# Expert gather and scatter as plain four-byte matmuls instead of two rounded parts, in a two-layer hybrid backbone with 64 experts

## The chip, the cores and the metric

The kernel runs on one core of a Trainium2 chip. A core has a tensor engine for matmuls (PE, whose weight loads are shown as PEld), a vector engine (DVE), a scalar engine (ACT), a general engine (POOL) and a sync engine (SP) that here only issues loads. Data lies in SBUF; matmuls write PSUM, eight banks of 512 four-byte numbers for each of 128 partitions. Sixteen DMA engines bring the weights from HBM. The metric is the time of one execution on the device in microseconds (us), lower being better.

## The reference

Two layers over 128 context tokens ("prompt") and 128 latent tokens ("sample"), width 1024, everything in float32. Each layer has four parallel mixers and then a mixture of experts, which is the part that matters here:

```python
def moe_ffn(h, w_router, b_router, w_gate, w_up, w_down, ws_gate, ws_up, ws_down):
    scores = jax.nn.sigmoid(jnp.einsum('btd,de->bte', h, w_router).astype(jnp.float32))
    _, idx = lax.top_k(scores + b_router.astype(jnp.float32), TOP_K)      # 6 of 64
    sel = jnp.take_along_axis(scores, idx, axis=-1)
    wts = ROUTE_SCALE * sel / jnp.sum(sel, axis=-1, keepdims=True)
    gate = jnp.sum(jax.nn.one_hot(idx, N_EXPERTS, dtype=jnp.float32) * wts[..., None], axis=-2).astype(h.dtype)
    hid = (jax.nn.silu(jnp.einsum('btd,edf->btef', h, w_gate))
           * jnp.einsum('btd,edf->btef', h, w_up) * gate[..., None])
    routed = jnp.einsum('btef,efd->btd', hid, w_down)
    shared = jnp.einsum('btf,fd->btd', jax.nn.silu(h @ ws_gate) * (h @ ws_up), ws_down)
    return routed + shared
```

Every expert has 3 MB of weights (gate and up 1024x256 each, down 256x1024), so a layer reads 192 MB for its 64 experts. The two groups share all weights, so the 256 tokens go through the experts together.

## The kernel before, in words

Weights pass through a ring of eight slots of 1 MB (`ring`, line 230). SP issues the loads in a fixed order (`load`, line 494, issue at line 503), two loads of half a slot each. The load of a slot waits until PE has finished with what the slot held before (`unit_used`, counted up by `used`).

Experts are worked through in 22 units a layer (`plan`, line 76). A unit fills the 128 rows of PE's output with the tokens of one, two or four experts, with 128, 64 or 32 places each. The order of units is the string in `plan`: F and M have two experts, S four, B one; G marks a half of the shared expert's first matmuls, D its down projection. PE's work for a unit (`unit`, line 1171) is, in this order:

1. The gate and up weights against the gathered tokens, in two halves of the contraction (line 1186). Each half frees its slots at its end: one slot per expert.
2. One fill of the gather for a later pair of units (line 1197), and the scatter of the unit before (line 1199), except after a shared half, which has done it.
3. Transposes of the hidden values and of the weighted selection (line 1207), and a second fill (line 1210).
4. The down weights (line 1219), in two column halves; a slot per expert is freed at the end.

The gather (`gather`, line 1069) brings tokens to places. A fill makes two blocks of 128 features: the tokens' normalised rows h, turned so that tokens are partitions, are the stationary operand, and a matrix of zeros and ones (`sel01`) is the moving one, 256 columns. A block needs both token groups. The rows h come out of PSUM in two parts: `h_hi`, rounded to a shorter four-byte format by ACT's copy (line 1451), and `h_lo`, the rounded rest, made by DVE in four splits of two instructions (`split`, line 1782). Each block is then four matmuls, hi and lo of each group. Before the first unit of a layer four fills are made at once (lines 1091 to 1097), and the first split stands on DVE ahead of the places of the first two units (line 1818); the other three come behind them.

The scatter (`scatter`, line 1077) adds a unit's output back to the tokens. The down matmuls leave it in PSUM banks 6 and 7, by halves. ACT writes a half, times the gate of its place (`gslot`), rounded into `y_hi` (line 1492), then DVE writes the rest into `y_lo` (line 1902), then the other half in the same way. The scatter multiplies eight blocks of each part with `slotT`, a matrix of zeros and ones from DVE (line 1890): 16 matmuls of 256 columns.

The shared halves (`shared`, line 1150) use weights that lie outside the ring, so they free no slot; each has a scatter in it.

Of the kernel before, what the change touches and what calls it, by code (L numbers as in the profile page):

```python
# [218 lines left out]
def build(nc, a, out):  # L219

    ctx = ExitStack()
    with ctx:
# [8 lines left out]
        F32R = mybir.dt.float32r  # L231
# [117 lines left out]
        sel01 = sb("sel01", [P, 2, NG, 2 * P], F32R)  # L349
        selw = sb("selw", [P, 2, NG, 2 * P])  # L350
        slotT = sb("slotT", [P, TT], F32R)
# [3 lines left out]
        y_hi = sb("y_hi", [P, D], F32R)  # L355
        y_lo = sb("y_lo", [P, D], F32R)

# [11 lines left out]
        with ExitStack() as slots:  # L369
            h_hi, h_lo = (slots.enter_context(nc.sbuf_tensor(n, [P, NG, D], F32R)) for n in ("h_hi", "h_lo"))  # L370
            hslots = slots.enter_context(nc.sbuf_tensor("hslots", [P, 2, KB, TT], F32))
# [33 lines left out]
        class Chain:  # L405
# [9 lines left out]
            def link(self, eng, ins):  # L415
# [28 lines left out]
                h_turned=1, hhi_done=1, h_split=4,  # L444
# [3 lines left out]
                y_half=NU, yhi_done=2 * NU, y_ready=2 * NU, shared_up=NG, moe_added=1,  # L448
# [201 lines left out]
        def _(pe):  # L650
# [25 lines left out]
            for l in range(DEPTH):  # L676
# [392 lines left out]
                def gather(buf, i, bank):  # L1069

                    for b in (2 * i, 2 * i + 1):
                        o = ps[:, bank, (b % 2) * 256:(b % 2 + 1) * 256]
                        for n, (part, g) in enumerate(((h_hi, 0), (h_lo, 0), (h_hi, 1), (h_lo, 1))):
                            m = mm(o, part[:, g, b * P:(b + 1) * P], sel01[:, buf, g, :], start=(n == 0), stop=(n == 3))  # L1074
                    m.then_inc(S["gathered"][0], 1)

                def scatter(u, last=False):

                    for h in range(BH):
                        wait(pe, "y_ready", l, 2 * u + h + 1)  # L1080
                        if u == 0 and h == 0:
                            wait(pe, "h_split", l, 4)
                        for b in range(h * BL, (h + 1) * BL):
                            for part in (y_hi, y_lo):
                                m = mm(ps[:, b // 2, (b % 2) * TT:(b % 2 + 1) * TT], y_block(part, b), slotT[:],  # L1085
                                       start=(u == 0 and part is y_hi and b % 2 == 0), stop=False, skip_group_check=True)
# [5 lines left out]
                wait(pe, "hhi_done", l, 1)  # L1092
                for i in range(4):
                    wait(pe, "h_split", l, i + 1)
# [19 lines left out]
                def visit(k):  # L1114

                    pe.wait_ge(V[l]["over_full"], 48 * k + 48)
                    wait(pe, "y_ready", l, 2 * NU)
# [141 lines left out]
        def _(act):  # L1259
# [18 lines left out]
            for l in range(DEPTH):  # L1278
# [172 lines left out]
                copy(h_hi[:].rearrange("p g n -> p (g n)"), ps[:, 0:4, :].rearrange("p b n -> p (b n)"), "hhi_done")  # L1451
# [17 lines left out]
                for t, (kind, u) in enumerate(x for x in STAGES if x[0] != "down"):  # L1469
# [17 lines left out]
                    for c in range(2):  # L1487
                        if c == 0:
                            wait(act, "y_half", l, u + 1)
                        else:  # L1490
# [460 lines left out]
```

## Time and profile before

| | |
|---|---|
| median of 3 runs | 1569.24 us (1562.07 to 1571.85) |
| profiled execution | 1567.68 us |
| its span, first to last instruction | 1565.9 us |
| PE busy | 1245.8 us (80%) |
| DVE busy, ACT busy | 380.9 us, 316.1 us |
| mean granted clock of PE | 0.883 of 2.4 GHz |
| DMA, mean over the span | 317 GB/s |

The profile is of one execution. A plain four-byte matmul stands in it as two rows, each with a weight load of its own; a matmul of the rounded format stands as one. The duration of a matmul's row reaches past the start of the next one, since matmuls are pipelined; how fast they follow one another is read from their starts, or from a stretch on the chain of waits. "Idle before" names what ended an engine's idle time ahead of an instruction.

### The profile page before, as it was taken

The numbers are of one execution on the slowest core, as the hardware profiler recorded it, in microseconds if no ns is written. First come the engines' busy times: TensorE is split into PE (matmuls) and PEld (weight loads), VectorE is DVE, ScalarE is ACT, GpSimd is POOL, SyncE is SP. The second block draws the span as 40 slices with busy tenths as digits, with TensorE's granted clock in tenths as the row PEclk, the third lists the DMA queues.
The fourth block names the chain that finished last, engine by engine and source line by source line (L and its number), as shares of the span: only waits on it lengthen the run. The fifth ranks groups of instructions, "written<-read, shape, count | busy, mean of one in ns | idle before, by whom it ended". The sixth has DMA issues, their size and how long they took to land.

```text
span 1565.9 us, 19555 instructions
## 1 busy us (share of the span) xinstructions
PE 1245.8 (80%) x7623; PEld 748.7 (48%) x7623; DVE 380.9 (24%) x760; ACT 316.1 (20%) x523; POOL 37.9 (2%) x71
## 2 busy tenths in 40 slices
PE   4899898787887778876858969978787877878575
PEld 2686668634433324343336848864343333434233
DVE  1114311522312222221221152253221221222123
ACT  1133320311211111110111251131111111211012
POOL 3000000200000000000000001000000000000000
PEclk8899789789989899898978986979999989989897
DMA  9847688499999999999992400239999999999992
GB/s 347 256 146 264 262 344 337 167 392 380 409 394 376 409 409 408 396 409 385 405 353 89 153 33 3 89 152 394 392 409 388 404 407 409 409 396 409 408 407 83
DMA packets 152334, 496.54 MB, mean 317 GB/s; under 512 B 16030, under 2 KB 36618, under 8 KB 151856
## 3 DMA queue, kind: packets, MB, share of 16 engines
q1 hardware_dynamic: 149712, 490.39, 81.1%
q0 software_dynamic: 2528, 4.88, 1.0%
q8 instruction: 62, 1.02, 0.3%
q14 instruction: 32, 0.26, 0.0%
HBM read 493.46 MB, written 1.74 MB: 316 GB/s over the span
## 4 chain that ended last, share of the span: by engine, by line
PE 51%; DMA 32%; SPq 8%; DVE 4%; ACT 3%; issue 2%; POOL 0%; DVEq 0%; POOLq 0%
DMA ring<-in_moe_w_up 21%; PE ps L1186 13%; DMA ring<-in_moe_w_down 8%; SPq L503 7%; PE ps L1219 7%; PE ps L757 5%; PE ps L1002 4%; PE ps L1074 3%; PE ps L942 3%; PE ps L764 3%; PE ps L709 2%; PE ps L1085 2%; PE ps L654 2%; DMA ring<-in_w_ada 1%; PE ps L1045 1%
## 5 line engine op out<-in xcount | busy, mean ns | idle before, releaser
L1186 PE MATMUL ps<-ring,hslots 128*32 128x512 f32 (+2 forms) x2048 | 381.9, 728 | 177.9 <-DMA ring<-in_moe_w_up 176.0
L1186 PEld LDWEIGHTS ps<-ring,hslots 128*32 128x32 f32 (+2 forms) x2048 | 113.1, 141 | 436.6 <-issue 433.6
L1219 PE MATMUL ps<-ring,hidT 128*32 128x512 f32 (+2 forms) x1024 | 168.2, 629 | 30.8 <-DMA ring<-in_moe_w_down 29.8
L1871 DVE TENSOR_TENSOR hid<-ps,silu_g 128x256 f32<-128x256 f32 x48 | 30.1, 627 | 516.8 <-ACT silu_g L1475 516.8
L1475 ACT ACTIVATE silu_g<-ps 128x256 f32<-128x256 f32 x48 | 18.4, 384 | 549.4 <-PE ps L1186 526.1
L1492 ACT ACTIVATE y_hi<-ps,gslot 128x512 fp32r<-128x512 f32 x88 | 102.2, 1162 | 122.5 <-PE ps L1219 122.5
L1902 DVE SCALAR_TENSOR_TENSOR y_lo<-ps,gslot,y_hi 128x512 fp32r<-128x512 f32 x88 | 97.4, 1110 | 113.8 <-ACT y_hi L1492 113.8
L1219 PEld LDWEIGHTS ps<-ring,hidT 128*32 128x32 f32 (+2 forms) x1024 | 50.3, 125 | 116.7 <-issue 110.7
L1074 PE MATMUL ps<-sel,h_hi 128*128 128x256 f32 x352 | 98.6, 312 | 1.2 <-DVE sel L1808 1.2
L1085 PE MATMUL ps<-slotT,y_hi 128*128 128x256 f32 x352 | 89.0, 291 | 2.0 <-DVE y_lo L1902 2.0
L1074 PE MATMUL ps<-sel,h_lo 128*128 128x256 f32 x352 | 89.6, 287 | 0.0
L757 PE MATMUL ps<-HX,ring 128*128 128x256 f32 x320 | 75.2, 398 | 14.6 <-ACT krT L1282 14.6
L1074 PEld LDWEIGHTS ps<-sel,h_hi 128*128 128x128 f32 x352 | 68.9, 196 | 36.1 <-issue 33.0
L1085 PE MATMUL ps<-slotT,y_lo 128*128 128x256 f32 x352 | 86.1, 283 | 0.0
L757 PEld LDWEIGHTS ps<-HX,ring 128*128 128x128 f32 x320 | 63.9, 201 | 25.5 <-issue 16.1
L1085 PEld LDWEIGHTS ps<-slotT,y_hi 128*128 128x128 f32 x352 | 67.0, 190 | 6.0 <-issue 3.2
L1074 PEld LDWEIGHTS ps<-sel,h_lo 128*128 128x128 f32 x352 | 69.0, 196 | 0.5 <-issue 0.5
L1085 PEld LDWEIGHTS ps<-slotT,y_lo 128*128 128x128 f32 x352 | 67.1, 191 | 1.4 <-issue 1.4
L709 PE MATMUL ps<-ring,scond 128*32 128x256 f32 x768 | 54.0, 434 | 10.6 <-DMA ring<-in_w_ada 10.1
L1002 PE MATMUL ps<-OT,ring 128*128 128x256 f32 x256 | 60.9, 401 | 1.5 <-DMA ring<-in_w_out 1.5
L1002 PEld LDWEIGHTS ps<-OT,ring 128*128 128x128 f32 x256 | 60.4, 329 | 3.3 <-DMA ring<-in_w_out 2.0
L1890 DVE TENSOR_SCALAR slotT<-ps 128x256 fp32r<-128x256 f32 x44 | 18.7, 424 | 129.0 <-ACT hslots L1455 121.6
(325 smaller groups left out, 1166.4 us busy)
## 6 DMA issues: line engine op xcount, KB each, us to landing
ring<-in_moe_w_gate SPq DMA_DIRECT2D x256, 512.0 KB, 9.1
ring<-in_moe_w_up SPq DMA_DIRECT2D x256, 512.0 KB, 10.6
ring<-in_moe_w_down SPq DMA_DIRECT2D x256, 512.0 KB, 8.8
ring<-in_w_ada SPq DMA_DIRECT2D x96, 512.0 KB, 10.1
ring<-in_w_in SPq DMA_DIRECT2D x36, 512.0 KB, 7.6
ring<-in_w_out SPq DMA_DIRECT2D x16, 512.0 KB, 8.4
shw<-in_sh_w_gate SPq DMA_DIRECT2D x2, 1024.0 KB, 7.6
shw<-in_sh_w_up SPq DMA_DIRECT2D x2, 1024.0 KB, 9.7
```

The source lines that it names most:

```text
L503: sp.dma_start(dst, src).then_inc(s, 16)
L709: m = mm(o, scond[:, b, :], cols[:, :, 2 * (c % 2):2 * (c % 2) + 2], start=(b == 0), stop=(b == KB - 1))
L757: m = mm(ps[:, bank, h * TT:(h + 1) * TT], lhs(h, b), hT[:, b, :], start=(b == 0), stop=(b == KB - 1))
L764: m = mm(ps[:, bank, g * 256:(g + 1) * 256], hT[:, b, g * T:(g + 1) * T], w[:, b, :], start=(b == 0), stop=(b == KB - 1))
L942: m = mm(ps[0:w, 6 - 2 * r + n // 4, (n % 4) * T + j * CK:(n % 4) * T + (j + 1) * CK], Kt[64 * r:64 * r + 64, j, n, 0:w], Qt[64 * r:64 * r ...
L1002: m = mm(ps[:, OUT_BANK[j], h * TT:(h + 1) * TT], block(w[:, i], 2 * j + h), OT[:, OUT_ORDER[2 * k + i], :], start=(k == 0 and h == 0 and ...
L1074: m = mm(o, part[:, g, b * P:(b + 1) * P], sel01[:, buf, g, :], start=(n == 0), stop=(n == 3))
L1085: m = mm(ps[:, b // 2, (b % 2) * TT:(b % 2 + 1) * TT], y_block(part, b), slotT[:], start=(u == 0 and part is y_hi and b % 2 == 0), stop=Fa ...
L1186: m = mm(ps[s * e:s * e + s, 5, :], hslots[:, buf, 4 * h + b, at + s * e:at + s * e + s], w[:, :, b, :], start=(h == 0 and b == 0), stop=( ...
L1219: m = mm(ps[s * e:s * e + s, 6 + c, :], hidT[:, f, s * e:s * e + s], w[:, f, c * 512:(c + 1) * 512], start=(f == 0), stop=(f == 1))
L1492: fn(y_half(y_hi, c), down_half(c), ACT.Copy, scale=gslot[:, 0:1])\
L1902: v.scalar_tensor_tensor(y_half(y_lo, c), down_half(c), gslot[:, 0:1], y_half(y_hi, c).bitcast(F32), ALU.mult, ALU.subtract).then_inc(S["y ...
```

## The change

The rounded parts go. `htok` holds h once, plain: ACT copies the prompt's half (signal `h_prompt`), DVE the sample's (`h_sample`), side by side. A block of a fill is two plain matmuls instead of four rounded ones. `ytok` holds a unit's output once: ACT writes the first half (`y_first`), DVE the second (`y_second`), each waiting for its own column half of the down matmuls. A scatter is eight plain matmuls instead of 16 rounded ones. `sel01` and `slotT` become plain four-byte matrices.

```diff
@@ gather, scatter and the start of the stage on PE
-                        for n, (part, g) in enumerate(((h_hi, 0), (h_lo, 0), (h_hi, 1), (h_lo, 1))):
-                            m = mm(o, part[:, g, b * P:(b + 1) * P], sel01[:, buf, g, :], start=(n == 0), stop=(n == 3))
+                        for g in range(NG):
+                            m = mm(o, htok[:, g, b * P:(b + 1) * P], sel01[:, buf, g, :], start=(g == 0), stop=(g == 1))
...
-                        wait(pe, "y_ready", l, 2 * u + h + 1)
-                        if u == 0 and h == 0:
-                            wait(pe, "h_split", l, 4)
+                        wait(pe, ("y_first", "y_second")[h], l, u + 1)
                         for b in range(h * BL, (h + 1) * BL):
-                            for part in (y_hi, y_lo):
-                                m = mm(ps[:, b // 2, (b % 2) * TT:(b % 2 + 1) * TT], y_block(part, b), slotT[:],
-                                       start=(u == 0 and part is y_hi and b % 2 == 0), stop=False, skip_group_check=True)
+                            m = mm(ps[:, b // 2, (b % 2) * TT:(b % 2 + 1) * TT], y_block(ytok, b), slotT[:],
+                                   start=(u == 0 and b % 2 == 0), stop=False, skip_group_check=True)
...
-                wait(pe, "hhi_done", l, 1)
+                wait(pe, "h_prompt", l, 1)
+                wait(pe, "h_sample", l, 1)
                 for i in range(4):
-                    wait(pe, "h_split", l, i + 1)
@@ ACT
-                copy(h_hi[:].rearrange("p g n -> p (g n)"), ps[:, 0:4, :].rearrange("p b n -> p (b n)"), "hhi_done")
+                copy(htok[:, 0], ps[:, 0:2, :].rearrange("p b n -> p (b n)"), "h_prompt")
...
-                    for c in range(2):
-                        if c == 0:
-                            wait(act, "y_half", l, u + 1)
-                        else:
-                            unit_done(act, l, unit_of(u, "down", 0, n - 1))
-                        fn(y_half(y_hi, c), down_half(c), ACT.Copy, scale=gslot[:, 0:1])\
-                            .then_inc(S["yhi_done"][0], 1)
+                    wait(act, "y_half", l, u + 1)
+                    fn(y_half(ytok, 0), down_half(0), ACT.Copy, scale=gslot[:, 0:1]).then_inc(S["y_first"][0], 1)
@@ DVE
-                wait(dve, "hhi_done", l, 1)
-                def split(i):
-                    c = slice(i * 256, (i + 1) * 256)
-                    for g in range(NG):
-                        x = v.tensor_tensor(h_lo[:, g, c], ps[:, 2 * g + i // 2, (i % 2) * 256:(i % 2 + 1) * 256],
-                                            h_hi[:, g, c].bitcast(F32), ALU.subtract)
-                    sig(x, "h_split")
-                split(0)
+                wait(dve, "h_turned", l, 1)
+                sig(v.tensor_copy(htok[:, 1], ps[:, 2:4, :].rearrange("p b n -> p (b n)")), "h_sample")
...
-                for i in range(1, 4):
-                    split(i)
...
-                    for c in range(2):
-                        wait(dve, "yhi_done", l, 2 * u + c + 1)
-                        v.scalar_tensor_tensor(y_half(y_lo, c), down_half(c), gslot[:, 0:1], y_half(y_hi, c).bitcast(F32),
-                                               ALU.mult, ALU.subtract).then_inc(S["y_ready"][0], 1)
+                    wait(dve, "slotT_ready", l, u + 1)
+                    unit_done(dve, l, unit_of(u, "down", 0, WORK[u][1] - 1))
+                    v.tensor_scalar(y_half(ytok, 1), down_half(1), gslot[:, 0:1], None, ALU.mult).then_inc(S["y_second"][0], 1)
```

What stands on the engines changes at three places. On DVE at the head of a layer's experts, from the last of the gates' arithmetic (`rg`) to the permutation's key, before (`h_lo` is the rounded rest, `sel` the matrix of zeros and ones):

```order
L1778 TENSOR_SCALAR rg<-sg,cnt 128x64 x2
L1786 TENSOR_TENSOR h_lo<-ps,h_hi 128x256 x2
L1792 SCALAR_TENSOR_TENSOR rg<-ps,sel 128x2x64
L1794 TENSOR_SCALAR rg<-rg 128x2x64
L1808 TENSOR_TENSOR sel<-rg,cst 128x2x128 x2
L1786 TENSOR_TENSOR h_lo<-ps,h_hi 128x256 x6
L1825 SCALAR_TENSOR_TENSOR key<-ps,cst 128x64
```

and after, on the same engine at the same place:

```order
L1769 TENSOR_SCALAR rg<-sg,cnt 128x64 x2
L1772 COPY htok<-ps 128x1024
L1774 SCALAR_TENSOR_TENSOR rg<-ps,sel 128x2x64
L1776 TENSOR_SCALAR rg<-rg 128x2x64
L1790 TENSOR_TENSOR sel<-rg,cst 128x2x128 x2
L1804 SCALAR_TENSOR_TENSOR key<-ps,cst 128x64
```

One copy stands where the first split stood, ahead of the matrices that the first gather needs, and the other splits are gone.

On PE after the change the second unit and the start of the third read like this, from the second unit's gate and up weights (line 1182 now) to the third's fill (before, each x4 of `htok` is eight matmuls of `h_hi` and `h_lo` in turn, and the x8 of `ytok` are 16 of `y_hi` and `y_lo`):

```order
L1182 MATMUL ps<-ring,hslots 64x512 x16
L1072 MATMUL ps<-sel,htok 128x256 x4
L1080 MATMUL ps<-slotT,ytok 128x256 x8
L652 MATMUL ps<-cst,hid 128x128 x2
L652 MATMUL ps<-cst,selw 128x128 x2
L1072 MATMUL ps<-sel,htok 128x256 x4
L1215 MATMUL ps<-ring,hidT 64x512 x8
L1182 MATMUL ps<-ring,hslots 32x512 x32
L1072 MATMUL ps<-sel,htok 128x256 x4
```

The fills and the scatter keep their places between the weights; only their number and kind differ.

## Rows read from the trace of the kernel before

**Rows 1.** The page: the chain that ended last, shares of the span by engine.

```profile
PE 51%; DMA 32%; SPq 8%; DVE 4%; ACT 3%; issue 2%; POOL 0%; DVEq 0%; POOLq 0%
```

**Rows 2.** Busy time by stretch: length, PE, PEld, DVE, ACT, POOL, clock, DMA share, GB/s.

```profile
306.00:806.00 500.00, 394.06 (x2363) 187.34 (x2363) 109.46 (x184) 83.30 (x115) 4.37 (x9) 0.89 1.01 395
1046.00:1540.00 494.00, 388.17 (x2371) 186.81 (x2370) 110.00 (x184) 84.82 (x117) 0.00 (x0) 0.91 0.99 391
```

**Rows 3.** The same view, four pieces of the first layer's expert stage.

```profile
315.00:330.00 15.00, 14.85 (x83) 7.39 (x83) 5.03 (x8) 3.69 (x5) 0.00 (x0) 1.00 0.99 370
375.00:390.00 15.00, 7.88 (x60) 4.02 (x64) 3.39 (x8) 1.36 (x3) 0.00 (x0) 0.86 0.94 350
405.00:420.00 15.00, 14.76 (x83) 7.43 (x83) 4.02 (x6) 3.69 (x5) 0.00 (x0) 1.00 1.03 410
465.00:480.00 15.00, 12.63 (x103) 6.60 (x102) 1.94 (x3) 1.53 (x4) 0.00 (x0) 1.00 0.90 328
```

**Rows 4.** The chain in order of time: start us, us, what (rows of it).

```profile
86.91 6.91 PE ps L764 x32
...
299.79 5.86 PE ps L1074 x32
...
328.61 1.91 PE ps L1085 x16
...
337.42 8.73 DMA ring<-in_moe_w_up
```

**Rows 5.** Groups by line and shape: busy us, mean ns | idle before, releaser.

```profile
L1492 ACT ACTIVATE y_hi<-ps,gslot 128x512 fp32r<-128x512 f32 x88 | 102.2, 1162 | 122.5 <-PE ps L1219 122.5
L1074 PE MATMUL ps<-sel,h_hi 128*128 128x256 f32 x352 | 98.6, 312 | 1.2 <-DVE sel L1808 1.2
L1902 DVE SCALAR_TENSOR_TENSOR y_lo<-ps,gslot,y_hi 128x512 fp32r<-128x512 f32 x88 | 97.4, 1110 | 113.8 <-ACT y_hi L1492 113.8
...
L1857 DVE COPY hslots<-ps 128x512 f32<-128x512 f32 x40 | 27.6, 691 | 1.5
```

**Rows 6.** Timeline of PE, a two-expert unit's halves: start us, us, instructions [idle before].

```profile
411.71 3.60 PE L1186 MATMUL ps<-ring,hslots 128*64 128x512 f32 x16
415.56 3.65 PE L1186 MATMUL ps<-ring,hslots 128*64 128x512 f32 x16 [0.24 <-DMA ring<-in_moe_w_up]
```

**Rows 7.** Timeline of DVE and PE at the head of the first layer's experts.

```profile
297.74 0.75 DVE L1786 TENSOR_TENSOR h_lo<-ps,h_hi 128x256 fp32r<-128x256 f32 x2
...
303.59 0.41 PE L1074 MATMUL ps<-sel,h_lo 128*128 128x256 f32 x1
303.80 0.32 PE L1074 MATMUL ps<-sel,h_hi 128*128 128x256 f32 x1
...
304.07 0.28 PE L1074 MATMUL ps<-sel,h_hi 128*128 128x256 f32 x1
304.19 0.28 PE L1074 MATMUL ps<-sel,h_lo 128*128 128x256 f32 x1
```

**Rows 8.** Timeline of PE around shared halves, and two waits for down weights.

```profile
346.28 6.28 PE L1186 MATMUL ps<-ring,hslots 128*32 128x512 f32 x32 [7.23 <-DMA ring<-in_moe_w_up]
...
361.50 7.13 PE L1157 MATMUL ps<-shw,HX 128*128 128x512 f32 x16
...
371.24 3.64 PE L1186 MATMUL ps<-ring,hslots 128*32 128x512 f32 x32 [0.47 <-ACT over_hT L1478]
376.87 3.64 PE L1186 MATMUL ps<-ring,hslots 128*32 128x512 f32 x32 [1.99 <-DMA ring<-in_moe_w_up]
...
453.19 0.64 PE L1219 MATMUL ps<-ring,hidT 128*32 128x512 f32 x4 [2.64 <-DMA ring<-in_moe_w_down]
...
1192.38 1.06 PE L1219 MATMUL ps<-ring,hidT 128*32 128x512 f32 x8 [1.46 <-DMA ring<-in_moe_w_down]
```

**Rows 9.** Load issues by line: count, KB each, median us from issue to landing.

```profile
ring<-in_moe_w_up SPq DMA_DIRECT2D x256, 512.0 KB, 10.6
...
wq<-in_mla_w_q_up POOLq DMA_DIRECT2D x2, 384.0 KB, 5.8
```

More of the change, by code:

```diff
@@ L230, in build @@
         ring = sb("ring", [P, RING, UNIT])
-        F32R = mybir.dt.float32r
         cst = sb("cst", [P, CONST_W])
@@ L346, in build @@
         order = sb("order", [P, NE], I32)
-        sel01 = sb("sel01", [P, 2, NG, 2 * P], F32R)
+        sel01 = sb("sel01", [P, 2, NG, 2 * P])
         selw = sb("selw", [P, 2, NG, 2 * P])
-        slotT = sb("slotT", [P, TT], F32R)
+        slotT = sb("slotT", [P, TT])
         silu_g = sb("silu_g", [P, 512])
@@ L354, in build @@
         hidT = sb("hidT", [P, 2, P])
-        y_hi = sb("y_hi", [P, D], F32R)
-        y_lo = sb("y_lo", [P, D], F32R)
+        ytok = sb("ytok", [P, D])
         with ExitStack() as routing:
@@ L369, in build @@
         with ExitStack() as slots:
-            h_hi, h_lo = (slots.enter_context(nc.sbuf_tensor(n, [P, NG, D], F32R)) for n in ("h_hi", "h_lo"))
+            htok = slots.enter_context(nc.sbuf_tensor("htok", [P, NG, D], F32))
             hslots = slots.enter_context(nc.sbuf_tensor("hslots", [P, 2, KB, TT], F32))
@@ L443, in build @@
                 route_done=1, route_exp=1, mask_ready=1, ranks_done=2, gates_ready=1,
-                h_turned=1, hhi_done=1, h_split=4,
+                h_turned=1, h_prompt=1, h_sample=1,
                 perm_ready=1, rg_turned=1, rg_copied=1, rg_placed=1, order_ready=1,
@@ L447, in build @@
                 silu_done=NST, hid_ready=NST, turned=NST, hidT_copied=NST, slotT_ready=NU,
-                y_half=NU, yhi_done=2 * NU, y_ready=2 * NU, shared_up=NG, moe_added=1,
+                y_half=NU, y_first=NU, y_second=NU, shared_up=NG, moe_added=1,
                 over_marked=1, sums_done=2, over_counted=1, over_listed=1)
@@ L1116, in visit @@
                     pe.wait_ge(V[l]["over_full"], 48 * k + 48)
-                    wait(pe, "y_ready", l, 2 * NU)
+                    wait(pe, "y_first", l, NU)
+                    wait(pe, "y_second", l, NU)
                     def gate_up(g):
@@ L1815, in weights @@
                     v.tensor_tensor(selw[:, (u // 2) % 2, :, (u % 2) * P:(u % 2 + 1) * P].rearrange("p g (e s) -> p g e s", e=n),
-                                    cols(sel01).bitcast(F32), bc(1), ALU.mult).then_inc(S["sel_ready"][0], 1)
+                                    cols(sel01), bc(1), ALU.mult).then_inc(S["sel_ready"][0], 1)
                 for u in range(2):
                     places(u)
-                for i in range(1, 4):
-                    split(i)
                 wait(dve, "ranks_done", l, 2)
```

## The prediction, made before the changed kernel ran

> **What bounds the kernel now.** I read the chain of waits first. It is split between the tensor engine and the weight loads: PE 51%, DMA 32% [rows 1]. Then I cut the span at the two expert stages, since only the expert stage of each layer is changed. They take 500 and 494 us, and in both the DMA engines are busy throughout (share 1.01 and 0.99, 395 and 391 GB/s) while PE is busy for 394 and 388 us [rows 2]. So as an average DMA is the bound and PE has some 105 us to spare per layer. The reader should distrust that average: a steady piece of the stage moves 410 GB/s, but other pieces only 370, 350 and 328 [rows 3]. In those the load queue ran dry because PE had not given slots back in time, and there every microsecond that PE loses is a microsecond of the whole. At 410 GB/s one slot (1 MB) takes 2.56 us, so a unit of four experts (12 slots) takes 30.7 us of DMA, of two experts 15.4 and of one expert 7.7. PE's work per unit is the same for all three.
>
> **What one unit costs PE.** A gather fill is 8 matmuls of rounded parts, a scatter 16. On the chain the 16 of a scatter take 1.91 us, 0.119 us each [rows 4]. A plain four-byte matmul of the same shape, 128x128 by 256 columns, stands in the trace in the input projection: 16 of them (32 rows, two to a matmul) take 6.91 us, 0.432 us each [rows 4]. The change replaces two of the first by one of the second: 0.238 becomes 0.432, +0.194 us per pair. The gathers' matmuls of first parts alone are 352 [rows 5], each with one of a second part, and the scatters have as many, so there are 704 pairs. A fill goes from 0.95 to 1.73 us (+0.78), a scatter from 1.91 to 3.46 (+1.55). A unit with two fills and one scatter gets 3.1 us longer on PE. In a two-expert unit PE now needs nearly all of its 15.4 us: between the start of the first half of one unit's weights at 411.71 and the second half it waited only 0.24 us for a load [rows 6]. Its own work is about 15.05 us, and becomes 18.15, more than the DMA needs.
>
> **The sum, for one layer.** Whether the 3.1 us are hidden is asked at each place.
>
> Head, before the first unit. The ring is full and DMA idle, so this is on the path in full. On DVE the first split (0.75 us at 297.74 [rows 7]) gives way to one copy of 128x1024. A copy of 128x512 out of PSUM takes 0.69 us [rows 5], so the new one lies between that and 1.38; I take 1.2, +0.45 us before the slot matrices and so before the first gather. ACT's copy of the other group is half of what it was and was done before DVE came to it, so it costs nothing. The three later splits go; they lay beside the gathers, and what followed them, the permutation, is read by PE only after the gathers, so nothing is won. The 32 gather matmuls took 5.86 us [rows 4]. They begin at half the clock, 0.21 us apart (303.59 and 303.80), and are 0.12 us apart by 304.07 [rows 7], 256 columns at 1.2 and near 2.4 GHz. So 4.0 us ran at half the clock. The 16 plain ones need 6.9 us at the full clock and 13.8 at half. With the same 4.0 us at half (4.6 matmuls) and 11.4 at full it is 8.9, +3.05. Head: +3.5, bounds +1.5 (all at full) and +8.4 (all at half).
>
> First two units (two experts each). PE is never idle there and DMA already falls to 370 GB/s [rows 3]. The first unit has two fills and no scatter, +1.55, passed on in full because the queue is dry. The second adds 3.1, passed on when its down slots come free; the loads behind it were queued and took 8.73 us for the last (the piece at 337.42 [rows 4]). So between 1.55 and 4.65; I take the middle, 3.1.
>
> First shared half. From the four-expert half at 346.28 to the one at 376.87 PE has no DMA wait worth the name; the shared block at 361.50 lies in it and gives no slot back [rows 8]. When the half at 371.24 frees its four slots DMA has run dry: 350 GB/s between 375 and 390 is 2.2 us lost [rows 3]. In this stretch the change adds two fills, the unit's scatter and the scatter of the shared block: 1.55 + 1.55 + 1.55 = +4.65, in full.
>
> Second shared half. It runs dry too, 328 GB/s between 465 and 480 [rows 3]. Here a wait of 2.64 us for the down weights at 453.19 takes most of the unit's 3.1; 0.46 is left, and 1.55 of the shared block's scatter: +2.0. In the second layer that wait is 1.46 us [rows 8], so +3.2 there.
>
> Three times a layer two two-expert units stand together. PE needs 36.3 us and DMA 30.8, so PE falls 5.5 us behind. The ring covers some of it: a slot's second load lands 10.6 us after issue, while a load of the other queue that has less ahead of it lands after 5.8 [rows 9], a reserve of some 4 to 5 us. About 1 us is left each time, +3, bounds 0 and 6.
>
> Two one-expert units. DMA needs 7.7 us and PE 18.15; before it was 15.05, so the reserve was used up already and more work on PE passes through: +3.1 at the first. The second has no fills, and its scatter's 1.55 partly meets a wait, so 0.4: together +3.5, bounds 0 and 6.
>
> Four-expert units elsewhere: nothing. PE waits in each of them for 30.7 us of loads, and the fills and scatters lie in these waits.
>
> The output halves. Before, ACT's 1.16 us and DVE's 1.11 us for a half ran one after the other [rows 5]; now ACT takes the first half and DVE the second. I take 1.1 for DVE's new operation, bounds 0.69 and 1.16. It lies under the next unit's 7 us of weights, so it wins nothing within the stage. At the layer's end the half is ready about 1.2 us earlier but the scatter takes 1.55 longer: 0, bounds -0.5 and +1.
>
> Layer one: 3.5 + 3.1 + 4.65 + 2.0 + 3 + 3.5 = 19.75; layer two 1.2 more, 20.95. Together +40.7 us on the profiled execution's 1567.68 (span 1565.9 and 1.8 around it; the median of the three runs is 1569.24, within 0.1% of it): 1608 us, 2.6% slower.
>
> **The rivals.**
>
> A. The ring hides everything but the head. For it: PE's 105 us to spare per layer. Against it: the dry windows. Then +7 for the two heads, 1575 us, no measurable change (about 1% can be told from none by a measurement of this kernel). It decides if the queue has more reserve than 5 us and the dry windows come from something else than PE. Chance 0.07.
>
> B. The clock gives part of it back. The half that started at 346.28 after a wait of 7.23 us took 6.28 us, the one at 371.24 after hardly any wait 3.64 [rows 8]: after an idle wait PE starts at half the clock. With more to do it waits less. If three such halves a layer keep the full clock, each frees its slots 2.6 us earlier, 8 us a layer: 1608 - 16 = 1592 us. Against it: the waits shrink only where they were short of 5 us, those of four-expert units stay. Chance 0.15. The Trainium skill (TensorE: Matmul & The Clock Gate, "Why this matters for your kernels") says that idle gaps between bursts of matmuls drop the clock and that keeping PE busy holds it. By that rule a change that lengthens PE's work is partly paid for, 1592; by the rows alone, where a half after a short wait (376.87, 1.99 us) already ran in 3.64 us [rows 8], little is left to win.
>
> C. PE becomes the bound in the whole stage: all 704 pairs on the path, +137 us, 1705 us. Against it: PE's 394 us plus 68 stay below 500. Chance 0.02.
>
> D. It gets faster: what is removed was on the path and the plain matmul costs no more than the pair. DVE's splits (2.8 us a layer) and a serial half (1.1 us a layer) would go: 1560 us. It decides if the plain one's 0.432 belongs to its place and not to it. Against it: every plain matmul of 256 columns with a contiguous stationary operand runs at that pace. Chance 0.03.
>
> **How the numbers follow.** My forecast 0.73. The low end takes in B, 1588; the high end lets the head run at half (+5 a layer) and the two-expert pairs pass on twice as much, with the first two units at their upper bound: 1608 + 2 x 11 = 1630. Slower by over 1%: forecast, B and C, 0.90. Within 1%: A and a little of B, 0.07. Faster by over 1%: hardly even D, 0.03.
>
> **What would show it.** In the changed profile gather and scatter stand with two rows a matmul, 704 rows each, 0.216 us apart; the gather before the first unit takes about 9 us; DVE has one copy of about 1.2 us and no splits; the shared halves show DMA below 350 GB/s for longer; the pairs of two-expert units have no DMA wait. If both stages grow by less than 10 us, the ring hid it (A). If the halves after a wait get shorter in number, B. I am wrong in the main if DMA's rate in the stage stays at 391 to 395 GB/s.

## The result, and the profile after

The changed kernel took 1607.28 us (median, 1599.43 to 1608.07), the kernel before 1570.55 beside it. The ratio is 1.0238, 95% interval 1.0190 to 1.0285: 37 us slower, 2.4%. The forecast was 1608. The profiled execution took 1608.07 us, its span is 1606.3 (before 1565.9).

The chain of waits of the changed kernel, shares by engine, answers to [rows 1]:

```profile
PE 67%; DMA 18%; SPq 6%; DVE 4%; ACT 3%; issue 2%; POOL 0%; ACTq 0%; DVEq 0%; POOLq 0%
```

PE had 51% of the chain and DMA 32%. A good part of the chain has moved from loads to PE.

The expert stages are cut here exactly, from the first gate weights to the last scatter, so that the two kernels can be set against each other. First the kernel before, by stretch, with the columns of [rows 2]:

```profile
306.00:808.00 502.00, 395.57 (x2372) 188.46 (x2371) 111.40 (x189) 83.30 (x115) 4.37 (x9) 0.89 1.01 395
1046.80:1541.30 494.50, 388.54 (x2372) 187.15 (x2371) 111.19 (x188) 84.61 (x116) 0.00 (x0) 0.91 0.99 391
```

Then the changed kernel, with four pieces that answer to [rows 3]: the first units, the stretch behind the first shared half, a pair of two-expert units, and the stretch behind the second shared half.

```profile
307.15:825.00 517.85, 443.20 (x2372) 227.23 (x2371) 87.43 (x167) 58.06 (x93) 1.51 (x3) 0.93 0.98 380
1064.40:1582.20 517.80, 443.23 (x2373) 227.42 (x2371) 87.53 (x167) 59.40 (x94) 0.00 (x0) 0.93 0.96 373
...
316.00:331.00 15.00, 14.65 (x69) 6.60 (x68) 3.01 (x6) 2.52 (x4) 0.00 (x0) 1.00 0.88 332
382.00:397.00 15.00, 9.59 (x68) 4.76 (x60) 3.39 (x8) 1.37 (x3) 0.00 (x0) 0.99 0.80 298
416.00:431.00 15.00, 15.00 (x72) 7.11 (x71) 1.87 (x3) 2.26 (x4) 0.00 (x0) 1.00 1.03 411
475.00:490.00 15.00, 14.03 (x98) 7.63 (x97) 1.91 (x3) 1.43 (x4) 0.00 (x0) 1.00 0.81 288
```

The stages grew by 15.9 and 23.3 us. The weights are the same, so DMA's rate fell, from 395 and 391 to 380 and 373 GB/s. It fell at the dry places: 370 became 332, 350 became 298, 328 became 288. In the pair of two-expert units it stayed at 411 while PE was busy in all 15 us.

These rows give the budget. PE's busy time in the two stages grew by 47.63 + 54.69 = 102.3 us, and its idle time (length less busy) fell from 106.43 + 105.96 to 74.65 + 74.57, by 63.2. The difference, 39.1 us, is what the stages grew by. The groups show where the 102.3 come from (the first two answer to the L1074 row of [rows 5], the last two to L1492 and L1902):

```profile
L1072 PE MATMUL ps<-sel,htok 128*128 128x256 f32 x704 | 173.9, 392 | 4.4 <-DVE sel L1790 2.3
L1080 PE MATMUL ps<-slotT,ytok 128*128 128x256 f32 x704 | 159.3, 379 | 0.0
...
L1881 DVE TENSOR_SCALAR ytok<-ps,gslot 128x512 f32<-128x512 f32 x44 | 49.4, 1123 | 116.3 <-PE ps L1215 116.3
L1484 ACT ACTIVATE ytok<-ps,gslot 128x512 f32<-128x512 f32 x44 | 51.7, 1175 | 99.4 <-PE ps L1215 99.4
```

There are 1408 rows for 704 plain matmuls. All but the 32 matmuls of the two heads lie in the stages, 672 of them, and at the forecast's 0.194 us more for each that is 130 us. PE's busy time grew by 28 us less. That much was given back, nearly all of it by the gate and up weights of four-expert units (groups by shape, before and after):

```profile
L1186 PE MATMUL ps<-ring,hslots 128*32 128x512 f32 x1408 | 221.4, 786 | 152.7 <-DMA ring<-in_moe_w_up 150.8 <-ACT over_hT L1478 1.9
```

```profile
L1182 PE MATMUL ps<-ring,hslots 128*32 128x512 f32 x1408 | 197.8, 713 | 107.9 <-DMA ring<-in_moe_w_up 105.6 <-ACT over_hT L1474 1.9
```

The same 1408 rows took 23.6 us less, behind 45 us less of waiting for loads. The granted clock of the stages rose from 0.89 and 0.91 to 0.93 of 2.4 GHz.

At the head, three steps of the chain (first head, one scatter, second head) and DVE's new copy from the timeline:

```profile
298.09 8.70 PE ps L1072 x32
...
332.11 3.45 PE ps L1080 x16
...
1054.92 9.15 PE ps L1072 x32
```

```profile
295.56 1.22 DVE L1772 COPY htok<-ps 128x1024 f32<-128x1024 f32 x1
```

The first head's gather takes 8.70 us where it took 5.86 [rows 4], a scatter 3.45 where it took 1.91. The fills and scatters stand where the order had them.

### The profile page after: what moved, and what is told of

It reads as the page before. It is cut to its first block, busy times and chain, and to the rows that moved or that the text cites. A ratio compares the mean times of both kernels' runs of the same rounds, so it can differ in the third digit from the quotient of the medians.

```text
span 1606.3 us, 19491 instructions
## 1 busy us (share of the span) xinstructions
PE 1350.9 (84%) x7623; PEld 829.4 (52%) x7623; DVE 329.3 (21%) x702; ACT 264.1 (16%) x479; POOL 37.9 (2%) x71
## 4 chain that ended last, share of the span: by engine, by line
PE 67%; DMA 18%; SPq 6%; DVE 4%; ACT 3%; issue 2%; POOL 0%; ACTq 0%; DVEq 0%; POOLq 0%
PE ps L1182 15%; DMA ring<-in_moe_w_up 13%; PE ps L1215 9%; PE ps L1072 8%; PE ps L1080 8%; SPq L501 5%; PE ps L755 5%; PE ps L1000 4%; DMA ring<-in_moe_w_down 3%; PE ps L940 3%; PE ps L762 3%; PE ps L652 2%; PE ps L707 2%; PE ps L1153 2%; DMA ring<-in_w_ada 1%
## 5 line engine op out<-in xcount | busy, mean ns | idle before, releaser
L1182 PE MATMUL ps<-ring,hslots 128*32 128x512 f32 (+2 forms) x2048 | 355.3, 676 | 114.5 <-DMA ring<-in_moe_w_up 112.1
L1072 PE MATMUL ps<-sel,htok 128*128 128x256 f32 x704 | 173.9, 392 | 4.4 <-DVE sel L1790 2.3
L1080 PE MATMUL ps<-slotT,ytok 128*128 128x256 f32 x704 | 159.3, 379 | 0.0
L1072 PEld LDWEIGHTS ps<-sel,htok 128*128 128x128 f32 x704 | 129.8, 193 | 54.4 <-issue 33.1
L1080 PEld LDWEIGHTS ps<-slotT,ytok 128*128 128x128 f32 x704 | 133.5, 190 | 22.2 <-issue 4.5
L1881 DVE TENSOR_SCALAR ytok<-ps,gslot 128x512 f32<-128x512 f32 x44 | 49.4, 1123 | 116.3 <-PE ps L1215 116.3
L1484 ACT ACTIVATE ytok<-ps,gslot 128x512 f32<-128x512 f32 x44 | 51.7, 1175 | 99.4 <-PE ps L1215 99.4
L707 PEld LDWEIGHTS ps<-ring,scond 128*32 128x32 f32 x768 | 26.6, 119 | 35.1 <-DMA ring<-in_w_ada 15.2
L762 PE MATMUL ps<-ring,HX 128*128 128x256 f32 x192 | 42.4, 379 | 0.0
L1451 ACT ACTIVATE hslots<-ps 128x512 f32<-128x512 f32 x48 | 28.7, 597 | 83.2 <-PE ps L1072 83.2
```

Source lines behind the costliest of these rows:

```text
L707: m = mm(o, scond[:, b, :], cols[:, :, 2 * (c % 2):2 * (c % 2) + 2], start=(b == 0), stop=(b == KB - 1))
L762: m = mm(ps[:, bank, g * 256:(g + 1) * 256], hT[:, b, g * T:(g + 1) * T], w[:, b, :], start=(b == 0), stop=(b == KB - 1))
L1072: m = mm(o, htok[:, g, b * P:(b + 1) * P], sel01[:, buf, g, :], start=(g == 0), stop=(g == 1))
L1182: m = mm(ps[s * e:s * e + s, 5, :], hslots[:, buf, 4 * h + b, at + s * e:at + s * e + s], w[:, :, b, :], start=(h == 0 and b == 0), stop=( ...
L1484: fn(y_half(ytok, 0), down_half(0), ACT.Copy, scale=gslot[:, 0:1]).then_inc(S["y_first"][0], 1)
L1881: v.tensor_scalar(y_half(ytok, 1), down_half(1), gslot[:, 0:1], None, ALU.mult).then_inc(S["y_second"][0], 1)
```

## The experiments

Twelve kernels ran, each timed in rounds against the kernel before. My theory: PE's longer work costs time where the load queue has run out of free slots, and is hidden elsewhere. Its rivals: PE's work costs the same wherever it stands; or the loss isn't PE's matmuls at all but the copies and signals that moved.

**One part of the change at a time.** `gather_plain` has the hunks of the change on `htok`, `sel01` and the head alone, `scatter_plain` those on `ytok` and `slotT` alone. Their matmuls, of the first and of the second kernel:

```diff
+                        for g in range(NG):
+                            m = mm(o, htok[:, g, b * P:(b + 1) * P], sel01[:, buf, g, :], start=(g == 0), stop=(g == 1))
...
+                            m = mm(ps[:, b // 2, (b % 2) * TT:(b % 2 + 1) * TT], y_block(ytok, b), slotT[:],
+                                   start=(u == 0 and b % 2 == 0), stop=False, skip_group_check=True)
```

> The gather alone is plain (two copies of h on ACT and DVE, two plain matmuls a block); the scatter keeps its two rounded parts. Ring theory (PE time counts only where the load queue runs dry, and the ring covers the first few microseconds): the heads cost +7 and the fills' 1.55 us a unit are mostly covered, +6 in both layers together; 13 us over the kernel before, about 1584. Rival, a cost in proportion (each added PE microsecond has the same share on the path): half of what is left of the measured 37 us after the heads, plus the heads, 22 us, about 1592.

> The scatter alone is plain; the gather keeps its two rounded parts. Ring theory: 1.55 us a unit and 1.55 in each shared half, +10 us in both layers, about 1581, so that this and the gather alone add up to some 23 us, well short of the 37 of both together. Proportional rival: 15 us, about 1585, and the two alone add up to 37.

Measured: gather alone 1581.72, ratio 1.0114 (1.0082 to 1.0146), +18 us; scatter alone 1577.47, ratio 1.0083 (1.0052 to 1.0114), +13. Both parts cost, and together 31 of the 37. The expectations aren't told apart: each run lies between its theory and its rival, with both inside its interval (13 to 23 us and 8 to 18), and the sum lies between the 23 of the theory and the 37 of proportional cost. These runs show only that both halves of the change are on the path.

**PE time alone.** Two kernels keep the rounded parts, copies and signals of before and issue rounded gather matmuls again, into a block that the real ones then overwrite: in all fills (`repeat_all`), or only in the four fills of the head (`repeat_head`).

```diff
-                def gather(buf, i, bank):
+                def gather(buf, i, bank, extra=0):
+                        for k in range(extra):
+                            mm(o, (h_hi, h_lo)[k % 2][:, 0, b * P:(b + 1) * P], sel01[:, buf, 0, :], start=(k == 0), stop=(k == extra - 1))
...
-                    gather(0, i, (4, 6)[i % 2])
+                    gather(0, i, (4, 6)[i % 2], 4)
...
-                        gather(1 - buf, 2 * (u % 2), 4)
+                        gather(1 - buf, 2 * (u % 2), 4, 6)
```

> The kernel before, with extra rounded matmuls put ahead of each fill into the same bank, overwritten by the real ones: 13 a unit pair of blocks and second fill alike, 26 a unit (26 x 0.119 = 3.1 us), and 32 more in each layer's head. Nothing else is changed, no plain matmul and no copy is moved. Ring theory: only PE's time counts, so +37 us (30 to 44), about 1607, as the changed kernel. Rival, the plain matmul or the new copies disturb something else (loads, other engines): under +15.

> The kernel before, with 32 extra rounded matmuls in the four fills of each layer's head alone (32 x 0.119 = 3.8 us a layer at the full clock). Ring theory: the head is on the path in full because the ring is full and the loads stand still, +7.6 us, about 1578. Rival: the full ring hides it, 0 to +2.

Measured: all 1596.80, ratio 1.0204 (1.0164 to 1.0245), +32 us, as the theory had it (30 to 44); head alone 1577.24, ratio 1.0077 (1.0052 to 1.0101), +12. PE time put in as plain repetition, with no copy or signal moved, brings most of what the change brings, so the second rival falls. The head passes on all that is put there: in the profile the two heads are 4.2 and 3.8 us longer, for 3.8 put into each. The median rose by more than the 7.6 put in (8 to 16 by its interval), and in the profile the stages behind the head, whose code is that of before, are 3.6 and 2.8 us longer. What these are stays open. They tell how far one layer's length in one profile can be trusted: to about 4 us.

**Which units.** Two more kernels repeat only in the fills of four-expert units (`n == 4`), or only in those of two-expert and one-expert units (`n != 4`), 3.1 us in each of ten units a layer.

```diff
-                        gather(1 - buf, 2 * (u % 2), 4)
+                        gather(1 - buf, 2 * (u % 2), 4, 6 * (n == 4))
...
-                        gather(1 - buf, 2 * (u % 2) + 1, 4)
+                        gather(1 - buf, 2 * (u % 2) + 1, 4, 7 * (n == 4))
```

> The kernel before with 26 more rounded matmuls (3.1 us) in the fills of each four-expert unit alone (10 units a layer have fills), none in the head. Theory as the prediction put it (they lie in the waits for 30.7 us of loads, except beside the two shared halves): about +7 us, 1573. A replay of the order with the traces' durations: +10. Rival (a unit's PE time costs the same wherever it stands, half of the 20 us that repeating in all units but not the head brought): +10, and the same as in the other units.

> The kernel before with 26 more rounded matmuls (3.1 us) in the fills of each two-expert and one-expert unit alone (10 units a layer have fills), none in the head. Theory as the prediction put it: first two units +6.2 at most, three pairs +3 and a one-expert unit +3.1 a layer, so +18 to +24; the replay: +15. Rival (the same wherever it stands): +10, as in the four-expert units.

Measured: four-expert units 1585.36, ratio 1.0112 (1.0088 to 1.0136), +17.5 us; the others 1578.17, ratio 1.0070 (1.0045 to 1.0096), +11. The theory as the prediction put it falls here on both sides: +17.5 where it had +7, +11 where it had 18 to 24. The rival's +10 wherever the work stands misses too in the four-expert units (14 to 21 by the interval) and fits in the others (7 to 15). Each run put 62 us into PE, of which 0.28 and 0.18 came out, where the head passes on all; so the place does count, but between the two kinds of units it counts the other way round than the theory had it. In the other units much is taken back by the next wait: after 6.2 us more in the first two, the first four-expert unit starts 6.2 us late, but its second half, behind a wait of 5.2 us, only 4.2. The timeline of a four-expert unit that stands by no shared half, and of the two units behind it, shows what happens to the 3.1 us there. The kernel before (weights only; gather, scatter and transposes stand between the second and third row):

```profile
527.84 5.34 PE L1186 MATMUL ps<-ring,hslots 128*32 128x512 f32 x32 [3.65 <-DMA ring<-in_moe_w_up]
...
538.10 5.95 PE L1186 MATMUL ps<-ring,hslots 128*32 128x512 f32 x32 [4.92 <-DMA ring<-in_moe_w_up]
...
548.41 3.64 PE L1219 MATMUL ps<-ring,hidT 128*32 128x512 f32 x32
...
553.45 1.08 PE L1186 MATMUL ps<-ring,hslots 128*64 128x512 f32 x4 [1.40 <-DMA ring<-in_moe_w_up]
...
573.88 5.13 PE L1186 MATMUL ps<-ring,hslots 128*32 128x512 f32 x32 [3.66 <-DMA ring<-in_moe_w_up]
```

The same unit with the repetition in four-expert units:

```profile
533.26 5.00 PE L1188 MATMUL ps<-ring,hslots 128*32 128x512 f32 x32 [3.66 <-DMA ring<-in_moe_w_up]
...
543.50 5.00 PE L1188 MATMUL ps<-ring,hslots 128*32 128x512 f32 x32 [5.24 <-DMA ring<-in_moe_w_up]
...
555.97 3.64 PE L1221 MATMUL ps<-ring,hidT 128*32 128x512 f32 x32
...
559.54 0.65 PE L1188 MATMUL ps<-ring,hslots 128*64 128x512 f32 x2
...
563.89 3.65 PE L1188 MATMUL ps<-ring,hslots 128*64 128x512 f32 x16 [0.70 <-DMA ring<-in_moe_w_up]
...
579.27 5.34 PE L1188 MATMUL ps<-ring,hslots 128*32 128x512 f32 x32 [3.71 <-DMA ring<-in_moe_w_up]
```

PE waits for loads before each half of the gate and up weights. The fills and the scatter come behind the last of these waits, and the down weights behind them were there already: their row has no wait. From the end of the second half to the down weights it was 548.41 - 544.05 = 4.36 us, and with the repetition 555.97 - 548.50 = 7.47: all 3.1 us. The four slots of the down weights are freed that much later. In this layer what follows takes it back: the second half itself ran 0.95 us quicker (5.00 for 5.95), the next unit's waits shrank (1.40 to none, and 1.46 to 0.70 before its second half), and the next four-expert unit starts 579.27 - 543.50 = 35.77 us behind the second half, before 573.88 - 538.10 = 35.78. In the second layer the same stretch is 1.7 us longer.

So this unit shows where the work stands, not what it costs. By the cuts of the table further down, 7.1 of the profile's 17.5 us lie at the two shared halves, as the prediction had them, 7.6 in other stretches, where it had nothing, and 2.8 outside the stages, in code that is that of before. The median shows that four-expert units pass on more than the theory's rule; which of them do isn't shown.

**One slot more, one less.** If the cost is a lack of free slots, a ninth slot must give it back. The memory came from laying small arrays of the mixers over others that are free by then. In the first three kernels (`after_nine`, `before_nine`, and the control `after_alias8` with eight slots) one of these arrays, the latent tokens' decays in the recurrent mixer, shares its place with rows that are written meanwhile, so that the mixer computes with other values there; the work is the same. `after_ring9` and `before_ring9` have that array in a place of its own. `seven_slots` takes a slot from the kernel before.

```diff
-RING = 8
+RING = 9
...
-        QD = sb("QD", [P, 4, T])
-        KD = sb("KD", [P, 4, T])
+        QD = Gc[:].rearrange("p (n g) t -> p n g t", g=NG)[:, :, 1, :]
+        KD = U[:, U_FN, :].rearrange("p (n t) -> p n t", t=T)
...
-        gs = sb("gs", [P, 512])
+        gs = U[:, U_HG, :]
+        lnv = U[:, U_SQ, 0:TT]
```

> The changed kernel with nine ring slots of 1 MB in place of eight (memory won by laying four small arrays over others, with two more waits of DVE ahead of the shared expert's gate). Theory (the change costs where the load queue has run out of free slots): a ninth slot is 2.56 us more of reserve at each such place, and a replay of the order of units with the traces' durations gives back about 14 us a layer, so about 1580 us. Rival (PE's longer work is on the path wherever it stands, slots or not): nothing comes back, within 5 us of the changed kernel's 1607.

> The control of the run with nine slots: the same arrays laid over others and the same two waits, with eight slots. Theory and rival alike: the changed kernel's 1607 us, within 3. If it is slower than that, the overlaid arrays cost something of their own, and the ninth slot is judged against this run.

> The kernel before with nine ring slots (the same overlaid arrays, and the second buffer of the gathered tokens in an array that is free in this stage). Theory (reserve): it has dry places too, though short ones; the replay gives 2.7 us a layer, so about 1564 us, 0.3% faster. Rival (no dry place to fill, DMA bound everywhere): within 2 us of the kernel before. A ninth slot must bring the kernel before much less than the changed one, by a factor of about five, if the change's cost is a lack of reserve.

> The kernel before with seven ring slots, nothing else changed. Theory (the reserve of about one or two slots is what hides PE's work): 2.56 us less of it at each place that empties the queue; the replay gives 25 to 57 us a layer, so 1620 to 1680 us. Rival (the reserve does not matter, DMA has work anyway): within 1% of the kernel before.

> The changed kernel with nine ring slots, the small arrays laid elsewhere than in the first try with nine. Theory (reserve): as in that try, 1569 us, within 4, so 37 us less than with eight slots. Rival (that try was quick because of what its overlaid arrays did to the mixers, not because of the slot): back towards 1607.

> The kernel before with nine ring slots, arrays laid elsewhere likewise; the candidate that would beat both kernels. Theory (reserve): 1546 us, within 4, about 1.3% faster than the kernel before. What the change costs with nine slots is then the difference of this run and the other: 23 us in place of 37. Rival: 1566.

| kernel | slots | median us | ratio to the kernel before |
|---|---|---|---|
| after_nine | 9 | 1569.48 | 1.0004 (0.9982 to 1.0027) |
| after_alias8 | 8 | 1606.49 | 1.0241 (1.0199 to 1.0283) |
| before_nine | 9 | 1546.00 | 0.9862 (0.9833 to 0.9890) |
| seven_slots | 7 | 1655.14 | 1.0571 (1.0532 to 1.0611) |
| after_ring9 | 9 | 1568.07 | 1.0017 (0.9997 to 1.0036) |
| before_ring9 | 9 | 1546.40 | 0.9869 (0.9846 to 0.9893) |

The overlaid arrays cost nothing that can be measured (1606.49 beside the changed kernel's 1607.28), and the ninth slot brings the changed kernel 38 us, back to where the kernel before is with eight. The direction is the theory's. The sizes are not: I had expected 28 us for the changed kernel and 5 for the one before, and the latter got 20. So the kernel before was itself short of slots, far more than I thought. A slot less costs it 88 us, a slot more wins 20. With nine slots the change costs 1568.07 - 1546.40 = 21.7 us (17 to 27 or so by the two intervals) in place of 37 (30 to 45). So of the 38 us that the ninth slot brings, 20 come without the change too; some 15 to 18, uncertain by 9 or so, are what the change had cost for want of a slot.

The kernel before with nine slots is the quickest of all, 1.3% faster than the kernel before. Behind its two shared halves no dry place is left, 410 and 409 GB/s where [rows 3] had 350 and 328:

```profile
368.00:383.00 15.00, 9.44 (x68) 4.35 (x64) 2.95 (x7) 1.37 (x3) 0.00 (x0) 0.89 1.03 410
453.00:468.00 15.00, 11.04 (x78) 4.99 (x80) 0.63 (x1) 0.77 (x2) 0.00 (x0) 0.90 1.03 409
```

In the changed kernel with nine slots they are 384 and 341, from 298 and 288:

```profile
375.00:390.00 15.00, 10.37 (x76) 5.02 (x68) 3.12 (x8) 1.36 (x3) 0.00 (x0) 1.00 1.00 384
466.00:481.00 15.00, 14.18 (x99) 7.72 (x97) 1.64 (x3) 1.15 (x3) 0.00 (x0) 1.00 0.92 341
```

## Why the prediction was right in the sum, and where its terms were not

The time (1608 for 1607.28) and the sign were right, and so was the reason in the main: PE's longer work slows the release of slots, and DMA runs dry. The runs with nine slots show it for some 15 to 18 of the 37 us. For the heads, some 7 us, `repeat_head` shows that PE's work there is on the path whole; for the rest there are only the starts of the units. That the sum came within 1 us is luck, as the table shows. The forecast's terms can be read from the starts of the units on PE: here those of the first units, and of a pair of two-expert units with what stands around it (timeline of PE in the changed kernel, answering to [rows 6] and [rows 8]):

```profile
307.15 3.65 PE L1182 MATMUL ps<-ring,hslots 128*64 128x512 f32 x16
...
323.15 7.04 PE L1182 MATMUL ps<-ring,hslots 128*64 128x512 f32 x32
...
341.24 3.64 PE L1182 MATMUL ps<-ring,hslots 128*32 128x512 f32 x32
350.23 6.39 PE L1182 MATMUL ps<-ring,hslots 128*32 128x512 f32 x32 [5.34 <-DMA ring<-in_moe_w_up]
...
379.95 7.42 PE L1182 MATMUL ps<-ring,hslots 128*32 128x512 f32 x64 [0.48 <-ACT over_hT L1474]
...
399.12 5.84 PE L1215 MATMUL ps<-ring,hidT 128*32 128x512 f32 x32 [7.05 <-DMA ring<-in_moe_w_down]
404.89 3.65 PE L1182 MATMUL ps<-ring,hslots 128*64 128x512 f32 x16
409.16 3.65 PE L1182 MATMUL ps<-ring,hslots 128*64 128x512 f32 x16 [0.61 <-DMA ring<-in_moe_w_up]
...
423.77 7.04 PE L1182 MATMUL ps<-ring,hslots 128*64 128x512 f32 x32
...
441.86 3.64 PE L1182 MATMUL ps<-ring,hslots 128*32 128x512 f32 x32
```

The table cuts both stages in the same way. A cut lies at the second half of a four-expert unit, where PE waits for a load, so that what such a wait takes back is counted; behind a shared half it lies at the first half of the next unit, which frees the slots that DMA then lacks. A stretch's growth is its length after less its length before. The first two units, for one, reach from 307.15 to 350.23 now, 43.08 us, and from 306.02 to 346.28 [rows 8] before, 40.26: +2.8. Three rows of before that aren't among those shown (the first unit, the first four-expert unit, the down weights behind the first shared half):

```profile
306.02 3.65 PE L1186 MATMUL ps<-ring,hslots 128*64 128x512 f32 x16
...
335.41 3.64 PE L1186 MATMUL ps<-ring,hslots 128*32 128x512 f32 x32
...
388.75 5.53 PE L1219 MATMUL ps<-ring,hidT 128*32 128x512 f32 x32 [5.10 <-DMA ring<-in_moe_w_down]
```

The last column has the same stretches in `after_alias8`, whose expert stages are those of the changed kernel: a second profile of the same work. The row of the one-expert units reaches from the second half ahead of the first of them to that of the second four-expert unit behind it, and from the second half ahead of the other to the end.

| stretch (us) | forecast | first layer | second layer | both in `after_alias8` |
|---|---|---|---|---|
| head, with the copy | 3.5 | 3.3 | 3.9 | 3.9, 3.6 |
| first two units | 3.1 | 2.8 | 3.5 | 2.7, 2.9 |
| first shared half | 4.65 | 4.8 | 4.7 | 3.5, 4.9 |
| second shared half | 2.0 / 3.2 | 0.7 | 3.2 | 0.6, 3.2 |
| three pairs of two-expert units | 3 | 3.1 | 2.7 | 4.2, 0.0 |
| two one-expert units, with the end | 3.5 | 3.6 | 7.1 | 0.9, 5.8 |
| four-expert units elsewhere | 0 | 1.0 | 2.2 | 1.6, 0.6 |
| sum | 19.75 / 20.95 | 19.3 | 27.3 | 17.4, 21.0 |

The upper four rows repeat to 1.3 us or better; the row of the pairs and that of the one-expert units are worth no more than some 3 to 4 us. In `repeat_head`, whose stages are those of before, they differ from before by 3.7 and -2.6, and by -1.0 and 3.1. The terms come to 46.6 us in one profile and 38.4 in the other, for the 40.7 forecast. The first is above the 37 us of the medians, because in that profile the rest of the span, whose code is that of before, was about 6 us shorter; the time between the two stages alone goes from 229 to 237 us over the runs.

**Prices of the operations.** Right. A fill came to 1.8 us and a scatter to 3.45 (1.73 and 3.46 forecast), DVE's copy to 1.22 (1.2, for 0.75 before), its half of the output to 1.12 (1.1). In the pair, one unit follows the other by 441.86 - 423.77 = 18.09 us (18.15).

**Head.** Right: 8.70 and 9.15 us for the gather (8.9), and 0.47 for the copy ahead of it. `repeat_head` shows that it passes on whole.

**First two units, first shared half.** Right in size. The 3.1 of the first was the middle of its bounds, and the step had no number for the wait that takes part of it back: from the first unit to the first four-expert one PE took 34.09 us for 29.39, 4.7 more, and its wait took 1.9 of this back (5.34 for 7.23). The shared half is right for the reason given. In it no wait takes anything: from 350.23 to 379.95 it is 29.72 us where it was 24.96. The slots come that much later, DMA's rate falls to 298 GB/s, and PE meets the loss as a wait of 7.05 us for the down weights (5.10 before).

**Second shared half.** Right in the second layer; in the first there was less left than forecast. The wait for the down weights that was to take most of the unit's 3.1 us is gone, as the step has it. But in the first layer the down weights behind that wait had also run slowly, 5.34 us for the 3.64 that they take now, and the 1.7 us that this wins cover the gap between 2.0 and 0.7. In the second layer they took 3.64 before as well. Before, and then the changed kernel:

```profile
453.19 5.34 PE L1219 MATMUL ps<-ring,hidT 128*32 128x512 f32 x32 [2.64 <-DMA ring<-in_moe_w_down]
...
1192.38 3.64 PE L1219 MATMUL ps<-ring,hidT 128*32 128x512 f32 x32 [1.46 <-DMA ring<-in_moe_w_down]
```

```profile
464.15 3.64 PE L1215 MATMUL ps<-ring,hidT 128*32 128x512 f32 x32
...
1218.60 3.64 PE L1215 MATMUL ps<-ring,hidT 128*32 128x512 f32 x32
```

**Pairs of two-expert units.** The sign in the timeline is there, no wait for loads in the second unit of a pair, and the row comes to about 3 us. But it moves as much in kernels with no change in it, so the size is not confirmed.

**One-expert units.** The first layer's 3.6 fits the 3.5, but the loss isn't where the step had it. Up to the second half of the four-expert unit behind the first one-expert unit nothing is lost (0.2 and -0.4 in the two layers), since the wait there shrank, in the first layer from 6.60 to 2.39 us. It comes in the stretch behind, to the second half of the next four-expert unit (3.7 and 3.2). In the second layer 4.3 us more were lost, 0.6 at the second one-expert unit (0.4 forecast) and 3.6 at the end of the stage, where the step on the output halves had 0. How much of this is the change's isn't shown: `repeat_head` has 1.2 and 1.7 us more in the same two stretches without any change there.

**Four-expert units elsewhere: nothing.** This step failed as a reason: "the fills and scatters lie in these waits". They lie behind them, as the timeline of `repeat_four` shows, and 3.1 us more in each four-expert unit cost 17.5 us over both layers, where the prediction's rule gave 7. In the change itself little of it is seen, 1.0 and 2.2 us; waits further on can take it back, and the next point may have stood against it too.

**The clock (rival B).** I gave it 0.15 and left it out of the sum. It was there. A four-expert unit's first half that comes after a unit with more PE work no longer waits, or waits less, and so runs at the full clock: the unit at 527.84 waited 3.65 us and took 5.34, at a mean granted clock of 0.68 of 2.4 GHz; in the changed kernel it starts without a wait at 539.21 and takes 3.64, at 1.00.

```profile
539.21 3.64 PE L1182 MATMUL ps<-ring,hslots 128*32 128x512 f32 x32
548.86 6.06 PE L1182 MATMUL ps<-ring,hslots 128*32 128x512 f32 x32 [6.01 <-DMA ring<-in_moe_w_up]
```

The rival's condition, three such halves a layer, was more than met: in the first layer five first halves went from 5.1 to 6.6 us down to 3.64, in the second four, and two second halves with them. Its time, 1592 us, did not come. Over both layers the rows gave back 23.6 us of PE time. The Trainium skill (TensorE: Matmul & The Clock Gate, "Why this matters for your kernels") has the rule that idle gaps between bursts of matmuls bring the clock down, and this trace agrees, with 0.89 and 0.91 before and 0.93 after. How much of the 23.6 reached the end isn't shown; no run held the clock fixed.

So the sum was right partly because errors met: four-expert units pass on PE time, and the clock gives some back, and I had both at nothing. How far the two cancel isn't measured.

**Rivals A, C and D.** A (all but the head hidden, 1575 us) falls with the result, and with the runs on single units. C (all 704 pairs on the path) would have been +137; PE's waits shrank by 63 us instead. D has nothing for it: the plain matmul's 0.432 us holds here too.

**The range.** The high end was added up wrongly: its three terms are 4.9 us for the head at half the clock, 3 for the pairs and 1.55 for the first two units, 9.45 a layer and not 11, so 1627 and not 1630. The result lies well inside either.

**What remains with nine slots.** By the same cuts, and both kernels with nine slots, the heads still lose 4.0 and 3.3 us, with the copy, and the first two units 2.4 and 3.7, together 13.4 of the 21.7. From the gather on PE has hardly any idle time in these (0.35 us) up to the wait that ends the first two units, so a slot more has little to cover them with. The first shared half, which lost 4.8 and 4.7, now loses 2.9 and 1.7. But the second, which lost 0.7 and 3.2, now loses 4.0 and 3.5: there the ninth slot helped the kernel before more than the changed one, whose DMA still falls to 341 GB/s behind it.

## What to carry to other kernels

PE's share of busy time says little about its slack when weights pass through a ring of few slots. Ask of each piece of PE work whether it stands before or behind the last wait for a load: before, the wait hides it, and behind, it delays the release of the slots that the next loads need, and costs time unless a later wait takes it back. Before an edit to the work itself, try one slot more and one less; that is a direct price for the reserve, here -20 and +88 us, and it can be worth more than the edit.

## What was not expected of the hardware

How steep the price of a slot is. The median from issue to landing of the up weights' loads (seven, eight [rows 9] and nine slots in the kernel before; nine in the changed one stands at 11.4) goes with it, as loads queue behind one another:

```profile
ring<-in_moe_w_up SPq DMA_DIRECT2D x256, 512.0 KB, 8.8
```

```profile
ring<-in_moe_w_up SPq DMA_DIRECT2D x256, 512.0 KB, 12.8
```

From 8.8 over 10.6 to 12.8 us: each slot lengthens the queue by about 2 us, a little less than the 2.56 us that a slot takes at the steady rate. In the changed kernel with eight slots it is 9.8, shorter than before; I take it that loads are issued later there and so have fewer ahead of them, which no run shows by itself. And the cost of PE work adds up from its places unevenly: 17.5 and 11 us from the two kinds of units and 12 from the head, 40 us, are more than the 32 that `repeat_all` measured with all three at once, though the intervals allow either.
